# Two query-projection pieces move from the output product to the row normalisation's transposes, and one weight split moves from GpSimd to VectorE

### What is the reference?

```python
out = (mixed * jax.nn.silu(g)) @ w_out
x = x + gate[:, None, :] * out               # end of the first block

h = rmsnorm(x, norm_mix_g[l])                # start of the second block
proj = h @ w_in[l]                           # sb_q, the "sbq" pieces, is a part of it
...
def rmsnorm(x, g):
    xf = x.astype(jnp.float32)
    y = xf * lax.rsqrt(jnp.mean(xf * xf, axis=-1, keepdims=True) + EPS)
    return (y * g.astype(jnp.float32)).astype(x.dtype)
```

### Which lines change?

The pieces 2 and 3 of `sbq` are taken out of the output product and put into `normed_transposes`. The transposes are put in another order: feature tiles 4 to 6 of the first two row tiles, the two pieces, feature tiles 0 to 3 of the first two row tiles, feature tiles 0 to 6 of the third row tile, and last feature tile 7 of all three. ScalarE sums the squares of row tile 2 before it copies `sbq`, no longer after. The subtraction of the first `KV` weight half, which GpSimd did between its second and third power of this stage, is done by VectorE after the last `diag`.

```diff
@@ GpSimd
         rsqrt(1, 0)
         rsqrt(1, 1)
-        lo_upto(E[-1]["end"] + 1)
         rsqrt(1, 2)
+        lo_n[0] += 1
         lo_upto(N_HALVES)
@@ TensorE, normed_transposes
-            for tiles, features in ((range(TT - 2), ORDER[::-1]), ((TT - 2,), ORDER)):
...
+            def normed(tiles, features):
+                for t in tiles:
+                    for f in features:
+                        last = pe.matmul(bank[H_BANK[f]][:, t * P:(t + 1) * P], X[:, t, f * P:(f + 1) * P],
+                                         diag[:, t, :], start=(t == 0), stop=True, skip_group_check=True)
+                        if t == TT - 2:
+                            last.then_inc(done[f // 4], 1)
+
+            for t in range(TT - 2):
+                pe.wait_ge(s("diag_ready"), t + 2)
+            normed(range(TT - 2), range(HK, KT - 1))
+            for i in (2, 3):
+                own_piece("sbq", i, own, OUT_BANK[0])
+            pe.wait_ge(freed["dve"], last_chunk["free_at"])
+            pe.wait_ge(s("act_by_feature"), 1)
+            normed(range(TT - 2), range(HK))
+            pe.wait_ge(s("diag_ready"), TT)
+            normed((TT - 2,), range(KT - 1))
+            pe.wait_ge(s("act_staged"), 2)
+            normed(range(TT - 1), (KT - 1,))
@@ TensorE, beside the output product
-                for i in (n - 9,) if n < 11 else (2, 3):
-                    own_piece("sbq", i, own, OUT_BANK[0])
+                if n < 11:
+                    own_piece("sbq", n - 9, own, OUT_BANK[0])
@@ ScalarE
-        row_squares((1,))
+        row_squares((1, 2))
         act.wait_ge(pieces_used, used_after("sbq"))
         act.activation(stage[1][:, :], bank[3][:, :], ACT.Copy, scale=SBD ** -0.5).then_inc(s("act_staged"), 1)
-        row_squares((2,))
@@ VectorE
+        def weights_lo(h):
+            w = ncols_of[h]
+            dve.wait_ge(hi_ready, h + 1)
+            dve.tensor_tensor(w_lo[h % SPLIT][:, :, 0:w],
+                              slot_buf[fill_slot[fill_of["half", h]]][:, 0:HK * w].rearrange("p (k n) -> p k n", k=HK),
+                              w_hi[h % SPLIT][:, :, 0:w].bitcast(F32), ALU.subtract).then_inc(lo_ready, 1)
@@ VectorE, after the last residual add
         row_mean(2)
         row_diag(2)
+        dve.wait_ge(lo_ready, E[-1]["end"])
+        weights_lo(E[-1]["end"])
         norm_lo(Hl, Hh, s("h_hi"), s("h_lo"), lambda f: col("mix_g", f), banks=H_BANK)
```

More of the change, by code:

```diff
@@ L1903, in _ @@
         hi_n, lo_n = [b_end], [0]
+        def weights_lo(h):
[4 more added lines that the diff above has]
+                              w_hi[h % SPLIT][:, :, 0:w].bitcast(F32), ALU.subtract).then_inc(lo_ready, 1)
         def lo_upto(n):
             while lo_n[0] < n:
[L1908 to L1913, removed]
+                weights_lo(lo_n[0])
                 lo_n[0] += 1
```

### What does the profiler show before the change?

The page is one execution under the profiler, slowest core; times in us unless marked ns, Lnnn a source line. Parts: engine busy times, 40 slices in busy tenths (PEclk is TensorE's granted clock), DMA queues, the critical chain, the costliest instruction groups (busy, mean ns, idle before and its releaser), DMA issues.

```text
span 750.8 us, 9440 instructions; the slowest of 8 cores (746.5 to 750.8 us)
## 1 busy us (share of the span) xinstructions
PE 699.7 (93%) x3852; PEld 428.0 (57%) x3852; DVE 339.5 (45%) x652; ACT 226.2 (30%) x405; POOL 175.4 (23%) x87
## 2 busy tenths in 40 slices
PE   0889999999999999999997999999999999899975
PEld 0456677767885655576655564555576666543321
DVE  5777995354786579763325123111402028710000
ACT  3534324323227666661113132110110136601010
POOL 2504612020149975010313222121220000000000
PEclk9999999999999999999999999999999999999998
DMA  8998342131231331039544658668794799999994
GB/s 260 316 302 296 113 133 78 57 109 59 69 101 60 133 103 37 7 112 304 201 163 126 236 167 287 232 224 280 238 338 153 262 311 325 337 332 316 337 331 164
DMA packets 52764, 150.36 MB, mean 200 GB/s; under 512 B 3945, under 2 KB 5481, under 8 KB 52722
## 3 DMA queue, kind: packets, MB, share of 16 engines
q1 hardware_dynamic: 44480, 134.63, 54.4%
q10 hardware_dynamic: 8242, 15.15, 6.3%
HBM read 145.03 MB, written 4.46 MB: 199 GB/s over the span
## 4 chain that ended last, share of the span: by engine, by line
PE 75%; issue 11%; DVE 6%; DMA 5%; ACT 2%; ACTq 1%; SPq 0%; POOLq 0%; POOL 0%; DVEq 0%
PE psum L767 34%; PE psum L1107 10%; DMA raw<-in_ada_w 5%; PE psum L1006 3%; PE psum L835 2%; PE psum L1310 2%; PE psum L1050 2%; PE psum L998 2%; PE psum L982 2%; PE psum L973 2%; PE psum L1290 2%; PE psum L981 1%; DVE AM L2205 1%; PE psum L1337 1%; PE psum L1119 1%
## 5 line engine op out<-in xcount | busy, mean ns | idle before, releaser
L673 POOL TENSOR_TENSOR rstd<-stat,neg_half 128x1 f32<-128x1 f32 (+5 forms) x17 | 29.7, 1744 | 366.9 <-DVE stat L2053 211.6
L767 PE MATMUL psum<-w_hi,h_hi 128*128 128x512 f32 (+1 forms) x256 | 104.6, 409 | 1.8 <-DVE h_lo L2027 1.8
L767 PE MATMUL psum<-w_hi,h_lo 128*128 128x512 f32 (+1 forms) x256 | 100.0, 391 | 0.0
L767 PE MATMUL psum<-w_lo,h_hi 128*128 128x512 f32 (+1 forms) x256 | 99.9, 390 | 0.0
L662 POOL TENSOR_TENSOR w_lo<-raw,w_hi 128x2048 fp32r<-128x2048 f32 x11 | 50.2, 4562 | 129.5 <-DVE w_hi L1927 129.5
L767 PEld LDWEIGHTS psum<-w_hi,h_hi 128*128 128x128 f32 x256 | 48.1, 188 | 23.7 <-issue 10.9
L767 PEld LDWEIGHTS psum<-w_lo,h_hi 128*128 128x128 f32 x256 | 48.1, 188 | 10.5
L767 PEld LDWEIGHTS psum<-w_hi,h_lo 128*128 128x128 f32 x256 | 48.1, 188 | 10.2 <-issue 1.0
L1998 DVE TENSOR_SCALAR steps<-keys,thr 128x512 bf16<-128x512 f32 x112 | 52.6, 546 | 2.4 <-PE psum L835 2.4
L1107 PE MATMUL psum<-raw,h_own 128*64 128x512 f32 x208 | 49.2, 602 | 0.0
L688 POOL TENSOR_SCALAR steps<-keys,thr 128x512 bf16<-128x512 f32 x16 | 35.3, 2217 | 50.9 <-PE psum L835 42.0
(11 more groups left out here) (465 smaller groups left out, 1252.2 us busy)
## 6 DMA issues: line engine op xcount, KB each, us to landing
raw<-in_w_in SPq DMA_DIRECT2D x43, 1024.0 KB, 8.7
raw<-in_ada_w SPq DMA_DIRECT2D x12, 1024.0 KB, 16.0
raw<-in_w_out SPq DMA_DIRECT2D x7, 1024.0 KB, 7.2
slot_pe<-in_w_in SPq DMA_DIRECT2D x7, 1024.0 KB, 9.6
bias_scratch<-bias_out ACTq DMA_DIRECT2D x16, 256.0 KB, 4.2
raw<-in_w_sc_proj SPq DMA_DIRECT2D x4, 1024.0 KB, 9.8
bias<-bias_scratch ACTq DMA_DIRECT2D x12, 256.0 KB, 3.1
slot_h_end<-in_w_in SPq DMA_DIRECT2D x3, 1024.0 KB, 10.8
```

Of the source, the lines that this page charges most:

```text
L673: pool.tensor_tensor(rstd[:, a:a + n], stat[:, a:a + n], neg_half[:, 0:n], ALU.pow).then_inc(s("rstd_ready"), 1)
L767: last = pe.matmul(out, lhs, rhs, start=(i == 0 and k == 0 and a == 0), stop=(i == c["halves"] - 1 and k == HK - 1 and a == 2))
```

### How long did it take before?

| what | us |
|---|---|
| median of three runs (lowest to highest) | 757.43 (756.45 to 757.85) |
| the profiled execution | 752.81 |
| its span on the slowest core, core 5 | 750.8 |
| spans of the eight cores | 746.5 to 750.8 |
| mean granted TensorE clock, cores 0 to 3 (median), 4 to 7 (median) | 0.998, 0.994 |
| TensorE busy in the span | 699.7 (93%) |
| VectorE's add of one half row tile into X, `L2272`, at 388.56 us, GpSimd idle | 0.69 |
| ScalarE's copy of one bank to `stage`, `L1735` | 0.60 |
| eight transposing products with `diag`, `L789`, at 399.46 us | 1.95 |
| TensorE's last product of `E[1]` starts | 399.22 |

### What happened to the run time?

Run time stayed within half a per cent, down by 0.49%.

| what | before | changed |
|---|---|---|
| median of 8 runs on the same chip, us | 757.42 | 755.01 |
| lowest, us | 756.45 | 752.06 |
| ratio of undisturbed runs, 95% interval | 1 | 0.9951 (0.9937 to 0.9966) |
| profiled execution, us | 752.81 | 752.33 |
| its span, slowest core, us | 750.8 (core 5) | 750.5 (core 2) |

By the ratio the change takes off 0.49%, that is 3.7 us of 757.4 (2.6 to 4.8).

What follows compares the result with a forecast made beforehand. The prediction took TensorE to bound the kernel nearly everywhere, except for its waits for the normalisation before the first KV product. From 757.4 us it took 1.5 for an earlier h and 0.8 for the clock: 755.1 us, range 753.3 to 756.9.

Steps and rivals of the forecast that it cites:

- Output product 3.6 us earlier: Taking the two pieces, 3.65 us, out ahead of the output product's last part ends that product 3.6 us earlier, near 396.0.
- The add leaves the path: The residual add of row tile 2 ends near 399.4 us instead of 403.1, the squares near 400.6; both leave the path.
- ScalarE's four transfers end last, 4.0 us of issue: After pieces (402.1) and copy (0.6), ScalarE issues four transfers (4.0); h starts near 406.9 instead of 408.36, 1.5 us off.
- The last wait, 1.7 us: TensorE's last wait, before the first KV product, shortens from 2.3 to 1.7 us.
- The clock: First KV products ran at granted clock 0.55 after TensorE's waits, 1.6 us lost; this may vanish, half counted, 0.8 us.
- What is given back at the end: Near the kernel's end, some 8 us of waits for weights might take a little of the gain back.
- The sum: Whole kernel: 757.4 - 1.5 - 0.8 = 755.1 us.
- The stated way to a slower time: Moved pieces' slots free 5.6 us later, loads slip, clock falls in transposes and pieces: 758.5 us; slower by over 0.2%: 0.05.

### Why the predicted time came out right and its credits wrong

**The cause of the gain.** The kernel became 0.49% faster, 3.7 us (2.6 to 4.8), since the weight split left GpSimd. The subtraction of 4.5 us ran beside VectorE's last add and held it up, and its end released three loads just ahead of ScalarE's four transfers. With the split alone moved to VectorE the kernel took 770.95 us where the kernel before took 773.7 on the same chip and the whole change 770.9; with the pieces alone moved, and the split left on GpSimd, it took 774.2, no gain. The pieces, the half of the change that is largest in the source, are worth little: 0.25 us in the stage on the four cores at the higher clock and 0.7 us on the other four, where the eight times each, 770.9 and 770.95 us in the median with and without them, can't tell (without its two executions at 806 us the whole change has 770.2).

**Output product 3.6 us earlier.** It was predicted from the duration of the two pieces, 3.65 us. It came: measured from TensorE's transposes of `stage[0]` inside the output product, a point ahead of all that changed (the common point below), the product's last matmul starts 5.9 us on instead of 9.6. But the credit was wrong, for two reasons. While what follows waits for GpSimd, an earlier end is worth nothing: with the pieces alone moved the add started 1.8 us nearer to the start of GpSimd's subtraction, took 4.52 us instead of 2.73, and ended where it had ended before, 13.5 us behind the common point. And with the split gone, ScalarE's copy waits for the moved pieces: its transfers begin 12.9 us behind the common point, where they begin 12.7 us behind it with the split alone moved and the output product as late as before.

**The add leaves the path.** The prediction let the add end near 399.4 us, 3.7 us earlier, by the earlier output product alone; it named the 2.73 us beside GpSimd's subtraction and the 0.69 without it, and took no term from them. The add did end that much earlier, 9.7 us behind the common point instead of 13.5, but by another way: it could start only 1.8 us earlier, behind a diag and the cast of a weight half on VectorE, and it became 2.0 us shorter, 0.69 us. That the time of its end came right is luck; with the pieces alone moved it came not at all. The two halves of the change were never priced apart, and it is the unpriced one that opened the path.

**ScalarE's four transfers end last, 4.0 us of issue.** The first half is right for h: in the changed kernel h starts 0.05 us after the fourth transfer is issued, on all eight cores. The size is the step that failed. The prediction took the 4.0 us of before over; they took 1.9 us on six cores and 2.8 to 2.9 on two (before: 3.1 to 4.3). So h started 3.4 us earlier in the median of the cores, 14.9 us behind the common point instead of 18.3, and not 1.5. That the issue's duration mattered so much was tested by moving three of the four transfers, and nothing else, to where ScalarE idled: the stage to the first KV product fell from 19.3 to 20.6 us to 17.9, with the add still at 2.74 us. Why they are shorter is only argued in part. Before, three loads were issued on the loading queue between 1.7 and 0.8 us ahead of them, the first two as soon as GpSimd's subtraction had ended (402.57 and 402.59 us); after, the loads come at the end of the transfers or behind them. But with the split alone moved, `own_mask` took 1.40 us with no load ahead, against 0.60 in the changed kernel; and the one transfer left behind the loads when the three others were moved away took 0.28 us. What sets the duration stays open.

**The last wait, 1.7 us.** TensorE was to wait 1.7 us for h before the first KV product. It waited 0.5 us on two cores and not at all on six: there its own transposes ended last, 16.5 us behind the common point, 0.5 us sooner than forecast. A still shorter issue on ScalarE would not have brought the first KV product of these cores forward, only the key piece behind it.

**The clock.** The prediction counted half of 1.6 us. Before, three cores of eight (2, 5 and 7) spent 4.4 to 4.5 us from the first KV product to the first key piece, at a granted clock of 0.55 in that stretch on core 5; the other five spent 3.5 us. After, all eight spent 3.3 to 3.5 us, and the stretch stood at 1.00 on the core of the profile, full speed, 2.4 GHz. So it was worth 1.0 us, on three cores, two of them among the three slowest of that execution; the 1.6 us were too much since part of the faster time is spent waiting for h anyway (0.5 us on each of the other five). Before the fall TensorE had waited 1.8 and then 2.0 to 2.7 us on these three; four cores whose second wait was 1.3 to 1.5 us kept their clock, but so did core 1 with 2.3 us, so the wait's length alone doesn't tell.

**What is given back at the end.** Some loss was allowed for, none in the sum. In the two profiled executions the part behind the stage was 1.2 us longer in the mean after the change, yet the timed gain of 3.7 us is that of the stage, 3.6 us. From two executions no loss can be read.

**The sum.** The median of 755.01 us lies beside the forecast of 755.1 by luck: of the eight executions three lie near 752 us, three near 755, one at 775 and one at 803. By the ratio the gain is 3.7 us where 2.3 were forecast, and 2.3 lies below its interval of 2.6 to 4.8. The chain itself was added up 0.2 us too late: 402.1, 0.6 and 4.0 give 406.7, and not 406.9. What was missing is the issue of the transfers. On the core from which the forecast was made h was to start 17.3 us behind the common point and started at 14.9: 2.1 of these 2.4 us are the issue, 1.9 us where the sum had 4.0, and the rest is that it began a little sooner, at 12.9 us.

**The stated way to a slower time** was that the slots of the moved pieces come free later and the loads behind them slip. The loads did slip, on core 0 from 13.0 to 14.3 us behind the common point (401.31 less 388.31, and 403.68 less 389.39), but they waited for the split and not for the pieces, and the time did not show it.

The Trainium skill, page "SBUF — State Buffer", section "Who interferes with whom", states that GpSimd and VectorE share a pair of ports as an exclusive lock, held for a whole instruction, against a VectorE operation with two inputs in SBUF or in a two-port mode. By that rule the loser waits to the winner's end, and the traces agree: the add ended 0.54 us after GpSimd's subtraction in the kernel before and with the pieces alone moved, however early it was started; with the split put behind the last power on GpSimd the diag ended 0.08 us after it; and the product that reads PSUM took 0.69 us beside the same subtraction.

### What carries over to other kernels?

Ahead of moving work into a wait, look at what ends the wait: here the add's end stood 0.54 us behind GpSimd's end, so no work moved on TensorE could bring it forward, and taking one GpSimd operation off the stage was worth alone nearly as much as the whole change (2.75 and 2.8 us). Read each issue of a transfer on a compute engine as work of that engine where the next operation behind it is on the path, and place it where the engine idles; the releaser that a profile names for that operation may be another. Work moved into a wait can come to stand in another engine's chain, as ScalarE's copy then waited for the pieces. Try the halves of a change apart: only that showed that the larger half brought less than 1 us.

### What did the runs show of the hardware that I had not expected?

- A VectorE operation that is held by GpSimd is not slowed in proportion, it ends with the other: a 128x512 f32 add took 0.69 us free and 1.6, 2.7 or 4.5 us beside GpSimd's subtraction, by how late it was started, and ended 0.54 to 0.56 us behind GpSimd's end each time. A `TENSOR_SCALAR` of 128x128 in f32 with a single input in SBUF was held in the same way, 4.53 us for 0.29.
- The issue of the same transfer on ScalarE's queue has no fixed price: `own_mask` took 0.60 us in the changed kernel, 0.64 to 1.44 before and up to 1.82 with the split alone moved, `fold` 0.35 to 2.78 us over all kernels.
- Equal programs differ by microseconds ahead of the point where they part: the start of the stage lay between 387.9 and 389.6 us over the cores of one profiled execution, and between 389.4 and 393.0 in the other.
